# A hybrid decoder trunk on eight cores: the decay products of query and key stand ahead of the convolution unit

## The diff under test

In `_period`, the token `D4` moves from behind `cv` (and `fin` of the step before) to directly behind `D3`. `D4` has work on VectorE alone: the product of the query with exp(b) (L961) and the product of the key with exp(-b) (L965). They wait for ScalarE's exponentials of `D3` (L760, L765). No instruction is added or removed, and every "." keeps its place among the other tokens.

```diff
--- before.py
+++ after.py
@@ -91,10 +91,10 @@
     out += [("D2", G, k), "."]
     if k:
         out.append(("N", G, k - 1))
-    out += [("D3", G, k), ("cv", G, k)]
+    out += [("D3", G, k), ("D4", G, k), ("cv", G, k)]
     if k:
         out.append(("fin", G, k - 1))
-    return out + [("D4", G, k), ".", ("T", G, k), ".", ("U", G, k), ".", "."]
+    return out + [".", ("T", G, k), ".", ("U", G, k), ".", "."]
```

## The computation

```python
def step(state, inp):                       # HGRN2, one chunk; q is silu'd, k = (1-lb)*sigmoid(-fp)
    qc, kc, vc, lc = inp
    b = jnp.cumsum(lc, axis=2)
    diff = b[:, :, :, None, :] - b[:, :, None, :, :]
    decay = jnp.where(causal, jnp.exp(jnp.where(causal, diff, 0.0)), 0.0)
    attn = jnp.einsum('bhtk,bhsk,bhtsk->bhts', qc, kc, decay)
    o = (jnp.einsum('bhts,bhsv->bhtv', attn, vc)
         + jnp.einsum('bhtk,bhkv->bhtv', qc * jnp.exp(b), state))
    b_last = b[:, :, -1:, :]
    new_state = (jnp.exp(b_last[:, :, 0, :])[..., None] * state
                 + jnp.einsum('bhsk,bhsv->bhkv', kc * jnp.exp(b_last - b), vc))
    return new_state, o
...
def short_conv_mix(bg, cg, xc, w_conv):
    z = cg * xc
...
    return bg * y                           # y: causal convolution of z, 3 taps, per channel
...
for l in range(DEPTH):
    h = rms_norm(x, g_mix[l])
    p = h @ w_in[l]
...
    x = x + merged @ w_o[l]
    h2 = rms_norm(x, g_ffn[l])
    x = x + jnp.square(jax.nn.relu(h2 @ w_ff1[l])) @ w_ff2[l]
```

## The kernel as it stood

| | |
|---|---|
| time, median of 3 runs | 4482.22 us (4481.47 to 4844.89) |
| profiled execution | 4488.59 us, span of the slowest core 4487.0 us (cores 4471.9 to 4487.0) |
| TensorE matmuls busy | 4222.9 us, 94% |
| VectorE busy | 2445.4 us, 54% |
| ScalarE busy | 1554.6 us, 35% |
| GpSimd busy | 350.6 us, 8% |
| granted TensorE clock, mean of each core | 0.979 to 0.985 |
| chain that ended last | PE 85%, DVE 6%, issue 4%, ACT 3%, DMA 1% |

### One profiled run, no edit

How to read it: one execution, slowest core, us unless ns; L and a number is a source line. 1 busy time by engine, 2 the same in 40 slices (tenths; PEclk the granted TensorE clock), 3 DMA queues, 4 the chain that set the end, 5 groups by cost and what they waited for, 6 DMA issues and landing times.

```text
span 4487.0 us, 67280 instructions; the slowest of 8 cores (4471.9 to 4487.0 us)
## 1 busy us (share of the span) xinstructions
PE 4222.9 (94%) x21439; PEld 2054.1 (46%) x21860; DVE 2445.4 (54%) x4303; ACT 1554.6 (35%) x2483; POOL 350.6 (8%) x665
## 2 busy tenths in 40 slices
PE   5679999999999999999999999999999999999998
PEld 3234544445444554445444454444544445444443
DVE  4544466555664456655565546655566545664544
ACT  3333333333333333333333333333333333443212
POOL 0000000000000000000000000000000000000000
PEclk9769999999999999999999999999999999999999
DMA  6324465444554455444554445544455445544544
GB/s 150 57 49 72 76 98 92 76 76 84 92 91 70 78 90 93 84 73 75 91 95 77 74 78 98 90 78 75 80 97 89 71 75 88 91 85 68 107 76 90
DMA packets 103298, 375.58 MB, mean 84 GB/s; under 512 B 11568, under 2 KB 12208, under 8 KB 102960
## 3 DMA queue, kind: packets, MB, share of 16 engines
q0 software_dynamic: 95184, 352.92, 46.8%
q1 hardware_dynamic: 7776, 18.32, 1.2%
HBM read 715.68 MB, written 8.39 MB: 161 GB/s over the span
## 4 chain that ended last, share of the span: by engine, by line
PE 85%; DVE 6%; issue 4%; ACT 3%; DMA 1%; DVEq 0%; ACTq 0%; SPq 0%; another core or an unknown queue 0%
PE bank L526 35%; PE bank L644 24%; PE bank L655 18%; PE bank L551 4%; DVE big L1027 1%; PE bank L542 1%; DVE big L965 1%; DVE hb L890 1%; PE bank L600 1%; DVE big L961 1%; DVE big L1018 1%; DMA xT_sb<-xT 1%; DVE big L1003 1%; PE bank L578 1%; DVE big L1024 0%
## 5 line engine op out<-in xcount | busy, mean ns | idle before, releaser
L644 PE MATMUL bank<-aT,wB 128*128 128x512 bf16 x4989 | 1137.5, 380 | 7.2 <-issue 0.4
L655 PE MATMUL bank<-hb,wB 128*128 128x512 bf16 x3987 | 913.9, 381 | 12.1 <-DVE hb L890 5.9
L526 PE MATMUL bank<-hb,wA 128*128 128x512 bf16 x3521 | 822.7, 388 | 4.9 <-issue 0.9
L644 PEld LDWEIGHTS bank<-aT,wB 128*128 128x128 bf16 x5120 | 496.8, 98 | 575.4 <-issue 6.4
L526 PE MATMUL bank<-hb,wB 128*128 128x512 bf16 x3030 | 697.9, 382 | 4.9 <-ACT big L803 2.7
L1056 DVE TENSOR_TENSOR xT_sb<-bank,xT_sb 128x512 f32<-128x512 f32 x640 | 427.9, 687 | 485.5 <-PE bank L644 484.5
L655 PEld LDWEIGHTS bank<-hb,wB 128*128 128x128 bf16 x4096 | 397.6, 98 | 469.9 <-issue 22.5
L526 PEld LDWEIGHTS bank<-hb,wA 128*128 128x128 bf16 x3584 | 357.2, 100 | 442.2 <-issue 48.6
L813 ACT ACTIVATE rlb<-bank 128x512 f32<-128x512 f32 x512 | 305.2, 596 | 704.1 <-PE bank L655 689.5
L1065 DVE TENSOR_TENSOR aT<-rlb 128x512 bf16<-128x512 f32 x512 | 344.1, 689 | 337.9 <-ACT rlb L813 337.9
L1044 DVE TENSOR_TENSOR big<-bank,big 128x512 f32<-128x512 f32 x384 | 264.5, 689 | 471.0 <-PE bank L526 427.0
(11 more groups left out here) (102 smaller groups left out, 2680.9 us busy)
## 6 DMA issues: line engine op xcount, KB each, us to landing
wB<-wst POOLq DMA_DIRECT2D x288, 512.0 KB, 5.1
wA<-wst POOLq DMA_DIRECT2D x128, 768.0 KB, 7.2
wB<-wst POOLq DMA_DIRECT2D x192, 384.0 KB, 4.6
wA<-wst POOLq DMA_DIRECT2D x48, 512.0 KB, 5.2
xT_sb<-xT SPq DMA_DIRECT2D x16, 512.0 KB, 23.3
yT<-big SPq DMA_DIRECT2D x32, 256.0 KB, 3.2
Rg<-bsgb SPq DMA_DIRECT2D x4, 256.0 KB, 3.3
WmT<-wsgT POOLq DMA_DIRECT2D x4, 128.0 KB, 5.1
```

The lines of the kernel that those rows point to most:

```text
L526: ins = pe.matmul(out=b[:, :], lhsT=w[:, kc, c0:c0 + 128], rhs=rhs[:, kc, tsl(tb)], start=(kc == 0), stop=(kc == nk - 1))
L644: ins = pe.matmul(out=b[:, :], lhsT=w[:, kc, (oc % 2) * 128:(oc % 2 + 1) * 128], rhs=aT[:, kc, tsl(tb)], start=(kc == 0), stop=(kc == 7))
L655: ins = pe.matmul(out=b[:, :], lhsT=w[:, kc, j * 128:(j + 1) * 128], rhs=hb[H % 2][:, kc, tsl(tb)], start=(kc == 0), stop=(kc == 7))
```

## Forecast, written ahead of the run

TensorE was taken to bound the kernel, its matmuls covering 94% of the span. 99 us (later passes) plus 35 (first pass) made 134; less some 6, 4482 - 128 = 4354 us, range 4336 to 4388.

## Timing with the edit

The kernel now needs 3.4% less time.

The kernel with the change took 4328.75 and 4329.41 us; the ratio to the kernel before is 0.9656, 95% interval 0.9628 to 0.9684, so it is 3.4% or about 153 us faster.

What follows compares the result with a forecast made beforehand.

Steps and rivals of the forecast that it cites:

- The step that VectorE has room for both products ahead of the convolution: VectorE idles 2.31 us before the convolution's products; query product fits there, key product (0.68) ends near 1323.5, convolution starts unchanged.
- The forecast rival: Late ScalarE exponentials make the products delay convolution, banks and evictions; 0.3 us lost per 64 steps, about 4500 us; slower: 0.01.
- The term of the later passes: In the 56 steps with feed-forward units the transposes no longer wait 1.77 us for the key: 99 us.
- The term of the first pass: Eight steps without feed-forward units: at most 4.4 us a step comes back, 35 us in all.
- The transfer of part of the wait to the state update: First pass: the state update's second half needs the bank freed at 136.65, against its start at 141.06: at most 4.4 us.
- The 6 us taken off for new short waits: Some 6 us deducted from 134 us: the convolution's start a little late, ScalarE's key copies.

## Afterwards

### Why the prediction was right in its mechanism and short in its size

**Main cause.** In each HGRN step of the kernel before, VectorE did the two decay products (of the query and of the key) behind the convolution's products and the normalisation, and TensorE, whose next work in its order was the transposes of the key, stood before them until the key product was done: 136.6 us over 64 steps. With the products ahead of the convolution this wait is 0.2 us, and the kernel takes 4329 instead of 4482 us. With the products only one place earlier than before (behind the convolution, ahead of the normalisation) the kernel took 4382 us, and over seven steps the wait fell by 10.68 us and the time by 10.66 us: a microsecond of wait was a microsecond of time. The Trainium skill, "PSUM — Partial Sum Buffer", section "Engine vs sequencer instructions", says that VectorE's queue is strict FIFO; the traces agree, since the key product (L965) starts behind whatever stands ahead of it in the list, in each of the three places in which it was put: at 1329.45 us behind the normalisation (1327.32) in the kernel before, at 1319.83 ahead of it (1320.43) when moved by one place, and at 1283.15 ahead of the convolution's first product (1283.84) in the kernel after.

**The step that VectorE has room for both products ahead of the convolution: right.** It stood idle there for the convolution's matmuls, 2.31 us in the step that was read. After the change the query product starts while the key's exponential still runs, and the convolution's first product follows the key product without a gap worth naming. The forecast rival, that the products would hold up the convolution and its banks for late exponentials, didn't come about: TensorE shows no wait in the steps with feed-forward units.

**The term of the later passes, 56 steps x 1.77 us of wait = 99 us: too small, and the step that failed most.** It priced a stop of TensorE at the wait alone. With the new order in the later passes alone the kernel was 113 us faster, and the waits were only 92 of them. On core 0, which gained 110 us in them, their part reads as follows.

- The waits themselves are 92 us. The count of 56 (seven passes of eight steps) was wrong, since the first step of each pass waits only 0.2 to 0.55 us (it has no normalisation of a step before ahead of the products); the other 49 waited 1.76 to 1.92 us, a few of them up to 2.27. The 1.77 us ended with the key product, at 1330.13; the transposes of that step started 0.15 us behind it, so that its wait was 1.92 us (core 4 before):

```profile
...
1330.28 0.38 PE L578 MATMUL bank<-ident,big 128*128 128x128 bf16 x4 [1.92 <-DVE big L965]
...
```

- A step in which TensorE stopped was 0.16 us longer than its wait explains: seven steps took 242.64 us with 12.96 us of waits and take 228.52 us without, so 14.12 for 12.96. With waits of 0.25 to 0.4 us the surplus was the same (231.98 - 228.52 = 3.46 for 2.28). This is about 8 us over 49 steps, and was not in the sum.
- Some steps of the kernel before were longer still, as the second of these (core 0 before; the third row is its first part; busy us and counts of PE, PEld, DVE, ACT and POOL, then the granted clock PEclk, DMA share, GB/s):

```profile
...
1181.00:1215.50 34.50, 32.38 (x169) 15.05 (x167) 21.07 (x40) 10.98 (x17) 2.64 (x5) 1.00 0.53 91
1215.50:1252.00 36.50, 34.58 (x177) 15.98 (x176) 21.45 (x41) 16.61 (x27) 2.64 (x5) 0.95 0.48 87
...
1215.50:1225.00 9.50, 9.50 (x49) 4.44 (x49) 4.72 (x11) 2.98 (x5) 0.53 (x1) 0.82 0.27 44
...
```

  The second stretch reaches from one transposes to the next; it takes 36.4 us where its neighbours take 34.7, its wait is the usual 1.92 us, and its granted clock is 0.95, all of it lost in the first 9.5 us (0.82 there): for part of them TensorE was at the lower of its levels, 1.2 instead of 2.4 GHz, behind a wait of 2.12 us. The transposes of the kernel after follow one another in all seven later passes at 32.64 or 32.65 us, with no such step. That is some 6 us within the steps and about 4 us between the passes, where restarts and the short first waits are in it. That the waits brought these dips on is likely, not shown. In a kernel of the old order, in which TensorE did matmuls of no use in most of the wait, no step of a later pass on cores 0 and 4 was longer than 35.1 us, where without them five were 36.25 to 36.95 us; but the time stayed the same (ratio 0.9995, 0.9985 to 1.0006), since those matmuls had a cost of their own where there was no wait to fill.

**The term of the first pass, at most 35 us: somewhat too small.** With all steps changed the kernel gained 153 us, with the later passes alone 113, which leaves 40. The prediction took 4.4 us a step as the most that could go, from the start of the state update (141.06 us in the step that was read) back to the end of the normalisation (136.65), which frees the bank of its second half. The transfer of part of the wait to the state update came as forecast, though it waits first for the bank of the convolution's last product. But the seven steps on core 0 lost 35.6 us, 5.1 each: the second half itself had started 0.38 us later than the first (core 4 before), so the bound was set too low.

```profile
...
141.44 0.31 PE L600 MATMUL bank<-zT,ktE 128*128 128x128 bf16 x1
...
```

The first start of L644 (the output projection) shows when the first pass was done; on core 0 it moved 36.4 us, from 442.0 to 405.6, on core 6 36.8 us. On core 4, the slowest of the profiled execution before, it moved 46.8 us (number of weight loads, min/median/max ns, first and last start; before, then after):

```profile
...
L644 PEld LDWEIGHTS bank<-aT,wB x5120: 97/98/152, 452.7 to 4467.0; 128*128 128x128 bf16 x197
...
```

```profile
...
L644 PEld LDWEIGHTS bank<-aT,wB x5120: 97/98/98, 405.9 to 4307.2; 128*128 128x128 bf16 x197
...
```

That surplus belongs to the profiled execution. This is 20 us of core 4 before the change:

```profile
...
320.00:340.00 20.00, 19.91 (x77) 8.31 (x77) 6.74 (x10) 6.92 (x12) 1.59 (x3) 0.81 0.41 63
...
```

TensorE was busy nearly all the time, at a granted clock of 0.81; core 5 shows 0.81 there too, the other six 1.00, and so does core 4 after the change. The profiled execution took 4488.59 us where eleven others of the same kernel took 4479.65 to 4482.57 us. The Trainium skill, "TensorE: Matmul & The Clock Gate", section "Seeing it yourself", tells of a limiter that takes a whole die to 13/16 of the clock, 0.8125, while three or more of its cores run dense matmuls. The level agrees; the rest does not: in this stretch TensorE was busy 19.9 to 20.0 of 20 us on all eight cores, and cores 6 and 7 of the same die and all four of the other show 1.00. It is no part of the 153 us.

**The 6 us taken off for new short waits: wrong in sign.** The prediction looked only for what might be lost again. In the steps with feed-forward units nothing was lost: all 49 have the same length to 0.01 us, and TensorE waits in none of them.

So the 25 us between the 128 of the prediction and the 153 measured are 14 in the later passes (113 for 99: the waits alone were 7 us less than the 99, and 21 us came on top, of which 8 are the 0.16 us beside each stop), 5 in the first pass (40 for 35), and the 6 taken off. That the errors in the count and in the cost of a stop partly cancelled is luck.

Not settled: of the 35.6 us that the seven first-pass steps lost on core 0, the waits in the trace explain 28.3 (37.2 us gone on the transposes and 6.9 on the key copies, 15.8 new on the banks), the clock about 2.3 (so much shorter were the seven steps when matmuls of no use in the wait raised the clock from 0.76 to 0.82), and restarts about 1, an estimate from the 0.16 us of the later passes; some 4 us were not traced. Nor were the 3 us by which the 113 exceed the 110 of core 0.

### What to carry to other kernels

Where the engine that bounds a kernel waits for another engine's last item in program order, look for idle time of that engine further up, with its inputs already there: an item moved into it cost nothing here, and what it was waited for came back one for one. All items that the waiting engine needs must move; with one of two moved, less than half came back (67 of 153 us). When the worth of such a move is added up, count the waits step by step over a whole pass instead of multiplying one that was read, and don't take something off without a row that shows it: steps without a stop were 0.16 us shorter than steps less their wait.

### What the runs showed of the hardware

- A stop of TensorE before the transposes cost 0.16 us beside the wait itself, the same for waits of 1.8 us and of 0.3 us.
- Without stops the rhythm is exact: 49 steps of 32.64 to 32.65 us on every pass but the first, on cores 0 and 4 alike. With stops of 1.8 us three of the 49 steps on core 0 were 1.7 us longer than the same step of other passes; the one that was read had a granted clock of 0.95.
- Filling the waits of the first pass with matmuls raised its mean granted clock from 0.76 to 0.82 but saved only 2.3 us in seven steps of 26.5 us: in this pass, where TensorE stood waiting for VectorE and ScalarE in every step, its clock was worth little.
